# One softmax over a dilated head's three groups, ahead of the weighted sums

### What does this kernel compute?

```python
q, k, v, z = jnp.split(h @ w_in, [G * E, 2 * G * E, 2 * G * E + E], axis=-1)
q = apply_rope(q.reshape(B, S, G, H, Dh), cos, sin)
k = apply_rope(k.reshape(B, S, G, H, Dh), cos, sin)
...
for g in range(G):
    r = DIL_RATES[g]                        # 1, 4, 16
    half = DIL_WINDOWS[g] // (2 * r)        # 64
    o, lse = banded_attention(to_strided(q[:, :, g], r), to_strided(k[:, :, g], r), to_strided(v, r), half)
    outs.append(from_strided(o, r, B)); lses.append(from_strided(lse, r, B))
wts = jax.nn.softmax(jnp.stack(lses, axis=0), axis=0)
o = jnp.sum(wts[..., None] * jnp.stack(outs, axis=0), axis=0)
y = o.reshape(B, S, E) * jax.nn.silu(z)
return y @ w_out
# banded_attention, per query: m = max(s); p = exp(s - m); l = sum(p); o = p @ v / l; lse = m + log(l)
```

### Which lines change?

The three groups of a head now keep their exponentials, not divided, in ten bundles of up to 512 columns (four for each of the first two groups, two for the third). Row maxima and sums of all groups are turned by TensorE, written to DRAM and read back with tokens in one order for all groups; nine small VectorE operations and one ScalarE exponential make the share of each group for each token; the shares go through DRAM again, are turned, and ScalarE multiplies each row of exponentials by its share. The matmuls with the values then sum all three groups into the same two PSUM banks, with strided outputs for groups two and three and twice the matmuls for group three, and VectorE multiplies the banks by silu(z). The copies of outputs and log sums, the spreading matmuls and the weighing are gone. The list of steps becomes a calendar of turns, 32 a head, one turn for every 12 matmuls; v and z are now each head's last products. Rope has two buffers for each of its parts, the modulation four in place of two and sums two columns at a time, and the first output products of the layer's end run up to the last slice among the last head's steps.

```diff
+        ropes = [Item(w_in, (G_RATES * n + g) * HEADS + hd) for g in range(G_RATES) for n in range(2)]
+        mods = [Item(ada_w, 6 * hd + n, False) for n in range(2 * G_RATES)]
+        if hd == 0:
+            items += ropes[:2] + mods[:2]
+        for n in range(2 if hd == 0 else 0, 2 * G_RATES):
+            items += [ropes[n], mods[n]]
         items += [Item(w_in, 2 * G_RATES * HEADS + hd), Item(w_in, (2 * G_RATES + 1) * HEADS + hd)]
...
+def tiles_of(j):
+
+    if j < 8:
+        return j // 4, [2 * (j % 4), 2 * (j % 4) + 1], 2 * P
+    return 2, list(range(4 * (j - 8), 4 * (j - 8) + 4)), P
...
+        if self.calendar is not None:
+            for make in self.calendar.pop(self.turn, ()):
+                make()
+            self.turn += 1
...
+            n = self.n_ropes
+            self.n_ropes += 1
+            self.calendar.setdefault(self.turn + 1, []).insert(0, lambda: self.add("rope_sum", *key, h, n))
...
-        banks, s_banks = self.ring([(0,), (1,), (2,)]), self.ring([(3,), (4,)])
-        t_banks, o_banks = self.ring([(5,), (6,)]), self.ring([(7,)])
+        banks, st_banks = self.ring([(0,), (1,), (2,)]), self.ring([(3,), (4,), (5,)])
+        o_banks = self.ring([(6, 7)])
...
+        def modulation(c):
+            n = self.take_block()
+            self.look_ahead()
+            self.raw_free[n] = ("mod_part_g", c)
+            a = self.n_sums % SUMS
+            self.n_sums += 1
+            self.add("mod_g", c, KD, n, a, self.acc_free[a])
+            if c % 2:
+                paired.append(c - 1)
+
+        def at(turn, make, *args):
+            self.calendar.setdefault(turn, []).append(lambda: make(*args))
+
+
+        def enter(hd):
+            b = TURNS * hd
+            for j in range(BUNDLES):
+                at(b + (10, 12, 14, 16, 18, 20, 22, 24, 26, 28)[j], scores, hd, j)
+                at(b + 37 + j, self.add, "scale", hd, j)
+                at(b + 38 + j, p_turn, hd, j)
+                at(b + 40 + j, values, hd, j)
+            for n in range(G_RATES):
+                at(b + 13 + 8 * n, mod_sums)
+            for t in range(len(VALUE_TURNS)):
+                at(b + 28 + t, v_turn, hd, t)
+            at(b + 30, lambda: self.add("stat_turn", hd, self.take(st_banks, "stat_rows", hd)))
+            at(b + 31, self.add, "stat_gather", hd)
+            at(b + 33, self.add, "mix", hd)
+            at(b + 35, self.add, "share_gather", hd)
+            at(b + 36, lambda: self.add("share_turn", hd, self.take(st_banks, "share", hd)))
+            at(b + 51, lambda: self.add("gate", hd, o_room[hd]))
...
+                if gi == 0:
+                    self.product_pair(wide_banks, src, [("rope", (0, n)) for n in range(2)], False)
+                    enter(0)
+                    self.turn = 8
+                    modulation(6 * KD)
+                    modulation(6 * KD + 1)
+                    continue
                 for n in range(2):
+                    if g == 0 and n == 0:
+                        enter(hd)
                     self.product(banks, src, "rope", gi, n)
-                    self.next_waiting()
-                    self.modulation("g", 6 * KD + 6 * hd + 2 * g + n, KD)
-                attend(gi)
-            combine(hd)
-        self.finish_sum()
+                    modulation(6 * KD + 6 * hd + 2 * g + n)
+            self.product(banks, src, "dil_v", hd)
+            self.product(banks, src, "dil_z", hd)
+
+
+        st_banks[0][:] = [(4,), (5,)]
         self.hand_on()
         self.add("leave_dilated")
-        todo = list(range(KD))
-        while self.waiting:
+        out_ring = self.all_rooms = self.ring([(b,) for b in range(8)])
+        blocks = [self.take_block() for _ in range(2)]
+        rooms = {}
+        for h in range(NH):
+            for k in range(KD - 1):
+                self.add("dil_y", k, h)
+            for d, n in enumerate(blocks):
+                rooms[h, d] = self.take(out_ring, *self.read_by("out", ("dil", d), h))
+                for k in range(0, KD - 1):
+                    self.add("mul", n, h, k, k + 1, rooms[h, d], ("d",))
+                    if k % 2:
+                        self.next_waiting()
+        while self.calendar:
...
+        rot, swp = area.sb("rot", [P, 2, HALF]), area.sb("swp", [P, 2, HALF])
+        prob = area.sb("prob", [P, BUNDLES, 4 * P])
         prob_t = area.sb("prob_t", [P, 2, 4, P])
+        more_acc = area.sb("more_acc", [P, SUMS - 2, P])
 
         stat = area.sb("stat", [P, 2, 3, G_RATES * NT])
+        share = area.sb("share", [P, G_RATES, NT])
...
+                elif kind == "mod_sums":
+                    c, s, room = a
+                    for work_done in room.after:
+                        q.wait_ge(*at(*work_done))
+                    q.wait_ge(*at("mod_part_g", c + 1))
+                    for n in range(2):
+                        done = e.matmul(bank_of(room)[:, n:n + 1], mod_part(s + n), ones[:, 0:1], start=True, stop=True)
+                    done.then_inc(*up("mod_part_read", c + 1))
...
+                elif kind == "stat_turn":
+                    hd, room = a
                     for work_done in room.after:
                         q.wait_ge(*at(*work_done))
-                    q.wait_ge(*at("p", gi, p, 1))
-                    for u, s, n, _, c0 in chunk_slots(g, p):
-                        done = e.transpose(blocks_of(room)[0:n, s, :], prob[:, p % 2, u, c0:c0 + n], ident[:, :])
-                    done.then_inc(*up("p_turn", gi, p))
+                    q.wait_ge(*at("p_exp", hd, BUNDLES - 1, 3))
+                    both = stat[:, hd % 2, 0:2, :].rearrange("p a b -> p (a b)")
+                    for g, r in enumerate((8, 2, 1)):
+                        done = e.matmul(bank_of(room)[0:2 * G_RATES * NT, g * P:(g + 1) * P], both, sorted_by(ident[:, :], r),
+                                        start=True, stop=True)
+                    done.then_inc(*up("stat_turned", hd))
+                elif kind == "share_turn":
+                    hd, room = a
+                    n = G_RATES * NT
+                    for work_done in room.after:
+                        q.wait_ge(*at(*work_done))
+                    q.wait_ge(*at("share_in", hd, 3))
+                    q.wait_ge(*at("share_sorted", hd))
+                    for g, rows in enumerate((share_sorted[:, 0, :], share_sorted[:, 1, :], share_rows)):
+                        done = e.matmul(bank_of(room)[:, g * n:(g + 1) * n], rows, ident[0:n, 0:n], start=True, stop=True)
+                    done.then_inc(*up("share_turned", hd))
...
+                        if g == 0:
+                            parts = [(bank_of(room)[:, P * t:P * t + P], 0, P)]
+                        elif g == 1:
+                            parts = [(psum[:, room.banks[t % 2], :].rearrange("p (i c) -> p c i", c=r)[:, t // 2, :], 0, P)]
+                        else:
+                            parts = [(psum[:, b, :].rearrange("p (i c) -> p c i", c=r)[:, t, :], P // 2 * n_b, P // 2)
+                                     for n_b, b in enumerate(room.banks)]
+                        for to, q0, n_q in parts:
+                            done = e.matmul(to, v_tok[g][0:n, ch, :], prob_t[0:n, j % 2, s, q0:q0 + n_q],
+                                            start=(s == 0 and j in (0, 2)), stop=(j == BUNDLES - 1 and s == 3))
...
-                elif kind == "lse_spread":
-                    hd, n, room = a
-                    for work_done in room.after:
-                        q.wait_ge(*at(*work_done))
-                    q.wait_ge(*at("lse_diag", hd, n))
-                    e.matmul(bank_of(room), ones[:, :], prob[:, n % 2, :, :].rearrange("p a b -> p (a b)"),
-                             start=True, stop=True).then_inc(*up("lse_spread", hd, n))
...
+                elif kind == "rope_sum":
+                    gi, j, h, b = a
+                    r, per = STRIDES[gi % G_RATES], HALF // STRIDES[gi % G_RATES]
+                    sines, cosines = swp[:, b % 2, :], rot[:, b % 2, :]
...
-                    q.wait_ge(*at("p_exp", gi, p, 1))
-                    e.reciprocal(s_of[:, 1, c:c + 2], s_of[:, 2, c:c + 2]).then_inc(*up("s_inverse", gi, p))
-                    q.wait_ge(*at("s_inverse", gi, p))
-                    for u in range(2):
-                        _, n, off, _ = tile_plan(g, 2 * p + u)
-                        e.tensor_scalar(prob[:, p % 2, u, off:off + n], prob[:, p % 2, u, off:off + n], s_of[:, 1, c + u:c + u + 1], None,
-                                        ALU.mult).then_inc(*up("p", gi, p, u))
...
+                    one, two, pair, sums = mix[:, 0, :], mix[:, 1, :], mix[:, 1:3, :], mix[:, 3:6, :]
+                    of_pair = one.unsqueeze(1).to_broadcast([8, 2, P])
+                    of_all = mix[:, 3, :].unsqueeze(1).to_broadcast([8, G_RATES, P])
+
+                    q.wait_ge(*at("stat_in", hd, 6))
```

(171 more changed lines are left out.)

331 lines of the change are left out of this document (149 added, 182 removed).

### What did one profiled run look like?

One profiled execution on the slowest core, in us unless ns is written; L12 is line 12 of the kernel. 1 busy time (PEld: TensorE's weight loads), 2 busy tenths in 40 slices (PEclk: granted clock), 3 DMA queues, 4 the chain that ended last, 5 costly groups with the idle time before them and its releaser, 6 DMA issues.

```text
span 3455.1 us, 34443 instructions
## 1 busy us (share of the span) xinstructions
PE 2978.4 (86%) x13129; PEld 2348.8 (68%) x13129; DVE 1685.1 (49%) x3025; ACT 1234.0 (36%) x2218; POOL 1081.4 (31%) x736
## 2 busy tenths in 40 slices
PE   6899998997878878797976987887579899999998
PEld 5777776776666657576764754544457788888886
DVE  3544445346455554636464536889954422212224
ACT  2311114344444444443445434554232421212122
POOL 2332223433333342433333232333103332323231
PEclk7999999998989999898987998888899999999998
DMA  6232331312111111112112121000011111111111
GB/s 179 55 98 62 85 86 55 119 50 58 41 54 44 49 37 49 49 37 61 37 49 74 32 73 45 25 1 1 1 49 43 37 46 52 45 54 42 56 40 64
DMA packets 315006, 184.32 MB, mean 53 GB/s; under 512 B 9246, under 2 KB 310234, under 8 KB 314586
## 3 DMA queue, kind: packets, MB, share of 16 engines
q1 hardware_dynamic: 314842, 182.12, 18.4%
HBM read 169.50 MB, written 12.60 MB: 53 GB/s over the span
## 4 chain that ended last, share of the span: by engine, by line
PE 55%; DVE 24%; ACT 8%; issue 6%; DMA 4%; POOL 3%; SPq 0%; DVEq 0%; ACTq 0%; POOLq 0%
PE psum L1101 45%; DVE work_t L1636 3%; DVE top_t L1634 3%; PE psum L1181 1%; DMA w_raw_t<-in_conv_w_in 1%; DVE swp_t L1502 1%; DVE rot_t L1500 1%; ACT swp_t L1814 1%; ACT prob_t L1833 1%; PE psum L1205 1%; DVE qk_t L1507 1%; DVE prob_t L1533 1%; PE psum L1159 1%; ACT swp_t L1813 1%; POOL w_lo_t L2058 1%
## 5 line engine op out<-in xcount | busy, mean ns | idle before, releaser
L1101 PE MATMUL psum<-h_hi_t,w_hi_t 128*128 128x512 f32 x2576 | 1061.9, 412 | 82.4 <-ACT swp_t L1814 38.2
L1101 PE MATMUL psum<-h_lo_t,w_hi_t 128*128 128x512 f32 x2576 | 1024.7, 398 | 0.0
L1101 PE MATMUL psum<-h_hi_t,w_lo_t 128*128 128x512 f32 x2576 | 1023.9, 397 | 0.0
L2058 POOL TENSOR_TENSOR w_lo_t<-w_raw_t,w_hi_t 128x1024 fp32r<-128x1024 f32 (+4 forms) x223 | 481.6, 2160 | 1684.8 <-ACT w_hi_t L1728 1684.8
L1101 PEld LDWEIGHTS psum<-h_hi_t,w_hi_t 128*128 128x128 f32 x2576 | 498.2, 193 | 205.3 <-ACT swp_t L1814 42.5
L1101 PEld LDWEIGHTS psum<-h_hi_t,w_lo_t 128*128 128x128 f32 x2576 | 495.9, 193 | 108.5
L1101 PEld LDWEIGHTS psum<-h_lo_t,w_hi_t 128*128 128x128 f32 x2576 | 497.9, 193 | 101.1 <-issue 4.4
L1728 ACT ACTIVATE w_hi_t<-w_raw_t 128x1024 fp32r<-128x1024 f32 (+4 forms) x223 | 211.0, 947 | 505.8 <-DMA w_raw_t<-in_conv_w_in 241.5
L1451 DVE SCALAR_TENSOR_TENSOR x_t<-psum,mod_t,x_t 128x512 f32<-128x512 f32 x128 | 95.9, 750 | 305.5 <-PE psum L1101 305.4
L1813 ACT ACTIVATE swp_t<-psum 64x512 f32<-64x512 f32 x96 | 57.1, 595 | 377.4 <-DVE rot_t L1500 377.3
L1634 DVE MAX8 top_t<-work_t 128x8 f32<-128x384 f32 (+5 forms) x192 | 171.3, 892 | 5.0
(11 more groups left out here) (232 smaller groups left out, 4512.1 us busy)
## 6 DMA issues: line engine op xcount, KB each, us to landing
w_raw_t<-in_dil_w_in SPq DMA_DIRECT2D x64, 512.0 KB, 4.5
w_raw_t<-in_ada_w SPq DMA_DIRECT2D x48, 512.0 KB, 5.7
w_raw_t<-in_f_w_in SPq DMA_DIRECT2D x44, 512.0 KB, 3.8
w_raw_t<-in_conv_w_in SPq DMA_DIRECT2D x32, 512.0 KB, 4.4
w_raw_t<-in_w_mod SPq DMA_DIRECT2D x32, 512.0 KB, 5.6
w_own_t<-in_w_mod SPq DMA_DIRECT2D x16, 512.0 KB, 7.4
x_park<-x_t SPq DMA_DIRECT2D x2, 4096.0 KB, 13.0
x_t<-x_park SPq DMA_DIRECT2D x16, 512.0 KB, 3.8
```

The source lines that it names most:

```text
L1101: done = e.matmul(bank_of(room), wp[:, s, k, :], ap[:, k, half_of(h)], start=(k == 0 and i == 0), stop=(k == kt - 1 and i == 2))
L2058: e.tensor_tensor(w_lo[:, s, 0:kt, :], w_raw[:, n % RAW, 0:kt, :], w_hi[:, s, 0:kt, :].bitcast(F32), ALU.subtract).then_inc(*up("w_lo", n))
```

### How fast was the old version?

| | before |
|---|---|
| median of three runs | 3457.63 us |
| profiled execution / its span | 3456.86 / 3455.1 us |
| granted clock, whole span | 0.927 |
| TensorE busy | 2978.4 us (86%) |
| VectorE / ScalarE / GpSimd busy | 1685.1 / 1234.0 / 1081.4 us |
| dilated layer, rope products first to last | 624.4 to 1819.1 us |

### Faster or slower?

New time over old: 0.944, so faster.

The changed kernel takes 3264.99 us (median of four runs, 3260.17 to 3268.43) beside 3458.46 us for the kernel before in the same rounds: a ratio of 0.944, 95% interval 0.9423 to 0.9456, about 193 us less. The profiled execution's span is 3266.6 us, before it was 3455.1. From the store of x at the stage's start to the next store of x, in the stage after, it is 1205.4 us (607.5 to 1812.9) where it was 1396.2 (604.5 to 2000.7): 190.8 us, so all of the gain lies in the dilated stage and its end.

The account below looks back on a forecast made before the run. TensorE was taken to set the dilated stage's pace without being full. Gains of 204 (nine tenths of 227), 15 and 35 us less 32 us of cost made 222 us: 3235 us predicted, 3150 to 3335 eight times in ten.

Parts of the forecast that it names:

- The waits for the probabilities and the rope swap go, nearly all of them: Dilated heads, TensorE: 100.1 us waiting for VectorE's division and 38.2 us for the rope swap go, counted at nine tenths.
- The spreading matmuls are worth 56.6 us busy and 31.9 us of waits: Dilated heads, TensorE: these matmuls go altogether, 56.6 us busy and 31.9 us idle ahead of them, counted at nine tenths.
- A fuller TensorE gets a clock nearer 0.96: Dilated stage: clock rises from 0.92 to nearer 0.96, 4% of some 870 us of matmuls, 35 us gained.
- ScalarE's products by the shares cost little, as copies of the same size go: ScalarE, dilated heads: new products cost about 88.3 us, as its 192 exponentials do; the copies that go were as much.
- The third group's doubled value matmuls and the small turns cost 32 us: TensorE, dilated heads: doubled value matmuls and small turns of sums and shares cost about 4 us a head, 32 us.
- The DRAM round trip of the shares stalls nothing in half the heads and a few us in the others: Dilated heads: four DRAM legs run under about six turns of some 4 us; no stall in half the heads.
- the way to a slower kernel: SyncE, ScalarE and VectorE stand still for transfers, 30 us or more a head, 240 us and more: 3480 us; slower 0.06.
- The last head's end gives 15 us: Stage's end: first output products run under the last head's chain, giving 15 of the 20 us idle there.

### Why the time came out near the forecast, and which steps missed

**The main cause** of the 193 us is that TensorE no longer stands idle in each dilated head for work of VectorE, ScalarE and GpSimd. A steady head went from 158.8 to 130.0 us, TensorE's idle time in it from 27.5 to 8.3 us, of which some 8.0 are a new wait. The largest part that a run isolates is the weighing of the three groups' outputs on VectorE and ScalarE: with it alone left out of the kernel before, the time was 3327.42 us, 130 us less, and the waits for the rope swap and the modulation sums had vanished. It was not the weighing, though, that made the transposes wait for the probabilities: 91.8 of 100.1 us stayed. Those waits came in part from an overfull list of steps, emptied in bursts: with the five turns that the weighing had held taken out as well, the time was 3292.06 us, the longest wait 2.2 us in place of 10.0. The 68.5 us that still stayed fell to 4.0 only in the changed kernel, where whole stretches of projections lie between scores and transposes. That last step was not tried alone.

The prediction was 3235 us, 3150 to 3335; the time lies in the range, 30 us above its middle. Step by step:

- *The waits for the probabilities and the rope swap go, nearly all of them.* Right: 100.1 to 4.0 us, and no row for the swap. The reasons were less sure than the sum. That VectorE's division made the first was not tested alone, and the bursts of the list, which made part of it (91.8 to 68.5 us), were not seen. The second was put to a second pair of rope buffers; with the weighing left out it vanished with single buffers too, so the weighing had made it, and what the second buffers give was not tried alone.
- *The spreading matmuls are worth 56.6 us busy and 31.9 us of waits.* The waits went; the matmul time was over-sized. Put back into the changed kernel's stream, they cost 40 us, 5.0 a head. There they were 45.8 us busy, with a mean record of 599 ns where it had been 714: before, in three heads looked at, half of the records took 592 ns and the longest, behind the waits, 1222.
- *Not in the sum at all:* 24.0 us of waits for the modulation sums and 12.8 for the turned values, which went too, all but 0.2 of them already with the weighing alone left out. They made up for some of what follows.
- *A fuller TensorE gets a clock nearer 0.96.* Right in a steady head: 0.91 before, 0.96 after. Worth in time: about 6 us a head, read from the kernel before without the weighing, where equal counts of matmuls took 125.2 us a head in place of 131.3 at 0.95, and 1117.7 us over the whole stage in place of 1159.4: 42 us beside the 35 of the sum. The 870 us of matmuls that the sum worked from stand in no row.
- *ScalarE's products by the shares cost little, as copies of the same size go.* Right: 77.0 us busy for 89.0 that went, and TensorE waited 4.0 us for them.
- *The third group's doubled value matmuls and the small turns cost 32 us.* Near: 7.0 us more busy in the value matmuls, 8.7 in the turns of the sums and 11.5 in those of the shares, 27.2 in all.
- *The DRAM round trip of the shares stalls nothing in half the heads and a few us in the others.* Wrong, and the largest miss: TensorE waited in every head, up to 8.4 us, 61.3 in all. Six turns were counted against four transfers. In a head followed through the traces the last transfer should have landed some 3 us after TensorE came to the shares (an estimate), so the turns were a little too few; the rest of its 7.75 us was not seen at all: SyncE, waiting for the shares, holds back a weight load, ScalarE then waits for that load, and the shares' own sorting stands behind it. With the shares three turns later the time was 3255.79 us, 9 less, in an interval that overlaps that of the changed kernel; with the weight load moved ahead in SyncE's order too, it was 3222.02 us and the wait 20.5 us. The load moved ahead alone was not run. This is the mechanism that was named as the way to a slower kernel, at about a quarter of the size feared.
- *Missed altogether:* the start of the stage. v and z moved to each head's end, so rope now comes first and waits for its tables, which land behind the 4 MB store of x: 25.2 us of TensorE. With the tables loaded ahead of that store the stall was 15.2 us; the time, 3257.93 us, does not settle what that gave.
- *The last head's end gives 15 us.* Not isolated by a run. After the last head's projections 9.1 us of 60 are idle on TensorE, where 20.5 of 62 were: 11 us. Seven heads at 28.9 us make 202; the stage gained 190.8; so start and end together lost 11, and the start's stall alone is 25.2. That leaves some 14 us that the end, the first head and all else gained.

So the sum came out close in part by luck: two stalls that were not foreseen at their size, 61.3 and 25.2 us, were partly paid by waits that were not counted.

### What carries over to other kernels?

Where several engines walk one list of steps in order, read each long wait back through the queue of the engine named, to whatever that engine was waiting for one entry earlier: here a late DMA issue showed up as a wait for the shares, and giving the shares more time alone gave 9 us, not clear of the noise, and issuing the load first gave 34 more. Transfers that wait for computed data should stand behind the loads that are already free to go, when one queue issues both. And when the order of a stage's products is changed, look at what the new first product needs: the old first ones may have been covering its loads.

### What did the runs show of the hardware?

VectorE's operations with both inputs in SBUF had no fixed price. In the kernel before, one addition of 128x512 f32 took 0.69 us with GpSimd idle and 2.77 us with GpSimd at work on a weight block (VectorE's and GpSimd's timelines):

```profile
1263.45 2.77 DVE L1570 TENSOR_TENSOR l_g_t<-l_g_t 128x512 f32<-128x512 f32 x1
...
1276.30 0.69 DVE L1570 TENSOR_TENSOR l_g_t<-l_g_t 128x512 f32<-128x512 f32 x1
```
```profile
1262.96 2.71 POOL L2058 TENSOR_TENSOR w_lo_t<-w_raw_t,w_hi_t 128x1024 fp32r<-128x1024 f32 x1 [8.42 <-ACT w_hi_t L1728]
```

In the kernel before, the product with the cosines, which reads PSUM and one SBUF tile, stayed between 673 and 693 ns in all 96 cases. The Trainium skill, page "SBUF — State Buffer", section "SBUF: two separate sides", says that VectorE and GpSimd share a pair of SBUF ports under an exclusive lock, taken by a VectorE operation with two SBUF inputs against a GpSimd operation that reads SBUF; the trace agrees, 2.77 us beside 0.69. Less work on VectorE alone did not make such operations shorter. The rope's last step, in the kernel before and in the one with the weighing left out of it (columns of the earlier trace rows):

```profile
L1507 DVE TENSOR_TENSOR qk_t<-rot_t,swp_t 128x512 f32<-128x512 f32 x96 | 118.1, 1230 | 3.3
```
```profile
L1504 DVE TENSOR_TENSOR qk_t<-rot_t,swp_t 128x512 f32<-128x512 f32 x96 | 138.9, 1447 | 3.3
```

It rose from 1230 to 1447 ns in the mean, and the product with the sines from 952 to 1058; in the changed kernel they took 1082 and 770. That they met GpSimd's work more often in the one and less often in the other is likely, and not shown.

Behind its long waits TensorE ran at its lower clock for a while: behind the 25.15 us stall of the changed kernel the matmuls start 0.43 us apart from 641.15 to 643.71 us, at a granted clock of 0.50 (1.2 GHz), where they start 0.23 us apart from 644.00 to 650.00 us, at 1.00 (2.4 GHz). So a wait cost somewhat more than its own length. With the weighing left out of the kernel before, TensorE's idle time over three heads fell by 31.0 us, and the same 1805 matmuls were 18.5 us cheaper.
